# Moving the last eight conditioning columns from TensorE to VectorE, with the projection units spread anew

### What is the reference?

```python
def layer(x, c, ctx, c_ctx, ...):
    sh1, sc1, g1, sh2, sc2, g2 = split(silu(c) @ w_ada + b_ada, 6)      # w_ada: 2048 x 12288
    csh1, csc1 = the first two of split(silu(c_ctx) @ w_ada + b_ada, 6)
    h_lat = rms_norm(x) * (1 + sc1) + sh1                               # 512 x 2048
    h_ctx = rms_norm(ctx) * (1 + csc1) + csh1                           # 256 x 2048
    u, v, q, i, ff, fb, g = split(h_lat @ w_in, 7)                      # w_in: 2048 x 7168
    a = gelu(u) * (w_s @ rms_norm(gelu(v)) + b_s)                       # 8 heads of 128, chunks of 128 tokens
    b = rms_norm(forward and backward gated scans of (q, i, ff), (q, i, fb)) * silu(g)
    x = x + g1 * (concat(a, b) @ w_out)
    h = rms_norm(x) * (1 + sc2) + sh2
    x = x + g2 * (relu(h @ w_ff1) ** 2 @ w_ff2)                         # 2048 x 8192 x 2048
    return rms_norm(x)
```

### What was edited?

VectorE sums all 64 columns: 128 tiles through `ada_w` and not 112. The 16 conditioning units, their products, the two picks and the copies on VectorE are gone, with their semaphores and the row buffer. The own units that stood between gate halves are spread anew: four between two halves up to the eighth place as before, then two or three and not groups of four own or four conditioning units. The steps of the heads from head 3 on get new places, and PLAN gets new counts: with heads 0 to 7 it places 114 tiles (103 before), and 14 (9 before) fall in the values stage. The bytes that are loaded are the same. Left out of the diff are the row buffer, the semaphores, a memset and the packing of the weights on the host.

```diff
--- before.py
+++ after.py
@@ -61,7 +61,7 @@
 EARLY = 6
 ADA1_SLOTS, ADA_SLOTS = 8, 3
 
-ADA_COLUMNS, ADA_GROUPS = 56, 2
+ADA_COLUMNS = 64
 
 
 PAIR_BLOCKS = ((0, 0), (0, 1), (1, 0), (1, 1), (2, 0), (3, 0))
@@ -83,27 +83,24 @@
 
 
 
-BETWEEN = ("oooooooo", "", "oooo", "oooo", "oooo", "oooo", "oooo", "oooo", "aaaa", "oooo",
-           "aaaa", "oooo", "oooo", "oooo", "aaaa", "oooo", "aaaa", "oooo", "oooo", "oooo")
+BETWEEN = (8, 0, 4, 4, 4, 4, 4, 4, 3, 3, 2, 3, 3, 2, 3, 3, 2, 3, 3, 2)
 
 
 def stream_order():
 
-    ada = iter([("ada", c, i) for c in range(ADA_GROUPS) for i in range(8)])
     own = iter([("own", n, i) for n in range(len(OWN_GROUPS)) for i in range(8)])
     gates = iter([("gate", h, d, half) for h in range(2, HEADS) for d in ((0, 1) if h >= RASTER_HEADS else (1,)) for half in range(2)])
     order = [("pair", i) for i in range(PAIR_UNITS)]
     for between in BETWEEN:
-        order += [next(own) if what == "o" else next(ada) for what in between]
+        order += [next(own) for _ in range(between)]
         order += [gate for gate in (next(gates, None),) if gate]
-    assert next(own, None) is None and next(ada, None) is None and next(gates, None) is None
+    assert next(own, None) is None and next(gates, None) is None
     return order
 
 
 ORDER = stream_order()
 UNIT_AT = {what: u for u, what in enumerate(ORDER)}
 OWN_OF = {u: what[1:] for u, what in enumerate(ORDER) if what[0] == "own"}
-ADA_OF = {u: what[1:] for u, what in enumerate(ORDER) if what[0] == "ada"}
 GATE_OF = {u: what[1:] for u, what in enumerate(ORDER) if what[0] == "gate"}
 SPLIT = [u for u, what in enumerate(ORDER) if what[0] in ("pair", "gate")]
 SPLIT_INDEX = {u: i for i, u in enumerate(SPLIT)}
@@ -130,11 +127,11 @@
     0: [(21, 1), (21, 4), (21, 6), (22, 0), (25, 0), (26, 1), (26, 3), (26, 5)],
     1: [(30, 0), (31, 4), (31, 6), (32, 0), (35, 0), (36, 1), (36, 3), (36, 5)],
     2: [(40, 0), (41, 4), (41, 6), (42, 0), (45, 0), (46, 1), (46, 3), (46, 5)],
-    3: [(50, 0), (51, 4), (51, 6), (52, 0), (56, 0), (56, 2), (56, 5), (56, 7)],
-    4: [(65, 0), (70, 0), (71, 2), (71, 5), (72, 0), (75, 0), (76, 3), (76, 5)],
-    5: [(81, 4), (86, 5), (87, 0), (90, 0), (91, 2), (91, 5), (92, 0), (95, 0)],
-    6: [(101, 2), (106, 1), (106, 4), (106, 7), (109, 0), (111, 1), (111, 5), (111, 7)],
-    7: [(113, 0), (114, 0), (114, 1), (115, 0), (115, 1), (116, 0), (116, 1), (117, 0)],
+    3: [(51, 0), (51, 4), (51, 6), (52, 0), (55, 0), (55, 2), (55, 5), (55, 7)],
+    4: [(62, 2), (66, 0), (66, 3), (66, 6), (67, 0), (70, 0), (70, 3), (70, 5)],
+    5: [(73, 6), (77, 4), (78, 0), (81, 0), (81, 3), (81, 6), (84, 1), (84, 4)],
+    6: [(88, 4), (92, 1), (92, 4), (92, 7), (94, 0), (95, 1), (95, 5), (95, 7)],
+    7: [(97, 0), (98, 0), (98, 1), (99, 0), (99, 1), (100, 0), (100, 1), (101, 0)],
 }
 assert all(u in GATE_OF or k == 0 or u >= U_VALUES for at in STEP_AT.values() for u, k in at)
 S_FAR = STEPS
@@ -142,8 +139,8 @@
 
 
 PLAN = (
-    (7, 0, 0, (1,) * 7, 1), (0, 0, 1, (1,) * 7, 1), (0, 0, 1, (1,) * 7, 1), (0, 0, 1, (1,) * 7, 1),
-    (2, 1, 4, (1,) * 7, 0), (1, 1, 4, (1,) * 7, 1), (1, 1, 4, (1,) * 7, 1), (1, 1, 3, (2,) * 7, 0))
+    (8, 0, 1, (1,) * 7, 1), (0, 0, 2, (1,) * 7, 1), (0, 0, 2, (1,) * 7, 1), (0, 0, 2, (1,) * 7, 2),
+    (2, 1, 5, (1,) * 7, 2), (1, 1, 5, (1,) * 7, 2), (1, 1, 4, (1,) * 7, 1), (1, 1, 3, (2,) * 7, 0))
 ADA_PLAN = []
 for _h in range(HEADS):
     _at = STEP_AT[_h]
@@ -160,17 +157,6 @@
 PLACES = [key for key, n, _ in ADA_PLAN for _ in range(n)]
 
 
-def group_step(c):
-
-    end = UNIT_AT["ada", c, 7]
-    h = min(h for h in STEP_AT if STEP_AT[h][1][0] > end)
-    return h, min(i for i in range(1, STEPS) if STEP_AT[h][i][0] > end)
-
-
-ADA_STEP = {group_step(c): c for c in range(ADA_GROUPS)}
-assert all(i <= 3 for _, i in ADA_STEP)
-
-
 def next_gate(n):
 
     return min((u for u in GATE_OF if u > own_end(n)), default=None)
...
@@ -980,17 +963,6 @@
                         dve.wait_ge(c_row_ready, 4)
                     w, sums = ada_w[:, m % ADA_SLOTS], ada_sums if half else mod2_flat
                     dve.scalar_tensor_tensor(w, w, 1.0, c_row[:, half], ALU.mult, ALU.mult, accum_out=sums[:, n:n + 1]).then_inc(ada_summed, 1)
-
-            def ada2_row_kept(c):
-                dve.wait_ge(unit_used, UNIT_AT["ada", c, 7] + 1)
-                dve.tensor_copy(ada2_row[:], B_ADA[:, 0:HALF // 2]).then_inc(ada2_rows, 1)
-
-            def ada2_cols_kept(c):
-
-                dve.wait_ge(ada2_cols, c + 1)
-                at = ADA_COLUMNS + 4 * c
-                src = B_ADA[:, HALF // 2:HALF // 2 + 4].rearrange("p (i s) -> p s i", s=2)
-                dve.tensor_copy(mod2_flat[:, at:at + 4].rearrange("p (s i) -> p s i", s=2), src).then_inc(ada2_taken, 1)
 
             def gmlp_squares():
                 dve.wait_ge(vg_made, 2)
@@ -1212,10 +1184,6 @@
                     grow(h, i)
                     merge(h, i - 1)
                     ada(("level", h, i - 1))
-                    if (h, i) in ADA_STEP:
-                        ada2_row_kept(ADA_STEP[h, i])
-                    if (h, i - 3) in ADA_STEP:
-                        ada2_cols_kept(ADA_STEP[h, i - 3])
                     if h == 2 and i == 4:
                         gmlp_squares()
                     if h == 3 and i == 4:
@@ -1231,7 +1199,6 @@
                 heads_scaled(g)
 
             dve.wait_ge(ada_summed, 2 * ADA_COLUMNS)
-            dve.wait_ge(ada2_taken, ADA_GROUPS)
             step(dve.tensor_tensor(mod2_flat, mod2_flat, ada_sums[:], ALU.add))
             settled()
             step(dve.tensor_tensor(mod2_flat, mod2_flat, B2, ALU.add))
@@ -1412,8 +1379,6 @@
                 if i == 0 and h == 0:
                     pe.wait_ge(own_out, 1)
                     pe.wait_ge(gate_ready, 4)
-                if (h, i - 2) in ADA_STEP:
-                    ada2_pick(ADA_STEP[h, i - 2])
                 if i == 0 and h == RASTER_HEADS:
                     pe.wait_ge(own_out, 2)
                 q = q_t[:, h] if i == 0 else met[:, i % 2, 1]
@@ -1428,24 +1393,6 @@
                 else:
                     mm = pe.matmul(B_SCORE[0:OWN, 0:OWN], met[:, i % 2, 0], q, start=True, stop=True)
                 mm.then_inc(scores_done, 1)
-
-            def ada2_units(u, c, i):
-
-                if i == 0:
-                    pe.wait_ge(*((ada2_taken, c) if c else (vg_made, 1)))
-                for kk in range(2):
-                    for s in range(2):
-                        a, k, at = 2 * kk + s, 2 * i + kk, kk * HALF + s * HALF // 2
-                        mm = pe.matmul(B_ADA[32 * a:32 * a + 32, 0:HALF // 2], cs_row[:, k:k + 32], raw_of(u)[:, at:at + HALF // 2], start=(i == 0), stop=(i == 7))
-                return mm
-
-            def ada2_pick(c):
-                pe.wait_ge(ada2_rows, c + 1)
-                pick = PICK.rearrange("p (s c) -> p s c", c=2)[:, :, 0]
-                for i in range(2):
-                    at = HALF // 2 + 2 * i
-                    mm = pe.matmul(B_ADA[:, at:at + 2], ada2_row[:, i * P:(i + 1) * P], pick, start=True, stop=True)
-                mm.then_inc(ada2_cols, 1)
 
             def far_scores(h):
 
@@ -1544,11 +1491,7 @@
                 wait_unit(u)
                 if u == PAIR_UNITS:
                     pe.wait_ge(own_ready, KT)
-                if u in ADA_OF:
-                    at(u, 0)
-                    mm = ada2_units(u, *ADA_OF[u])
-                else:
-                    mm = own_units(u, *OWN_OF[u]) if u in OWN_OF else gate_units(u, *GATE_OF[u])
+                mm = own_units(u, *OWN_OF[u]) if u in OWN_OF else gate_units(u, *GATE_OF[u])
                 mm.then_inc(unit_used, 1)
 
             def turn_tokens(kt):
@@ -1569,8 +1512,6 @@
                 pe.wait_ge(turns_kept, kt + 1)
                 if kt == 0:
                     pe.wait_ge(s_lo_kept, 4 * (g + 1))
-                if n == 1:
-                    pe.wait_ge(ada2_taken, ADA_GROUPS)
                 if n >= 2:
                     pe.wait_ge(mixed_kept, n - 1)
                 dst = P_BANKS[n % 2][:, 0:4 * OWN]
...
```

More of the change, by code:

```diff
@@ L311, in build @@
         gates_1 = work("gates_1", 65, [P, 2 * SEQ + CTX])
-        ada2_row = work("ada2_row", 71, [P, HALF // 2])
         p_sb = work("p_sb", 71, [P, 2, 4 * OWN])
@@ L406, in build @@
         own_scaled, own_ready, spread_made, spread_done = sem("own_scaled"), sem("own_ready"), sem("spread_made"), sem("spread_done")
-        ada2_rows, ada2_cols, ada2_taken = sem("ada2_rows"), sem("ada2_cols"), sem("ada2_taken")
         turns_done, turns_kept = sem("turns_done"), sem("turns_kept")
@@ L883, in _ @@
             dve.memset(cs_row[:, KT:], 0.0).then_inc(cs_zeroed, 1)
-            step(dve.memset(ada_sums[:, ADA_COLUMNS:], 0.0))
             dve.wait_ge(const_landed, 16)
@@ L1737 @@
     w_ada2 = w_ada[:, 2 * D:]
-    by_ada = wide_units(w_ada2[:, P * ADA_COLUMNS:])
     parts = []
@@ L1743 @@
             parts.append(by_kind[kind][8 * half + what[2]][None])
```

(2 more changed lines are left out.)

### What did one profiled run look like?

How to read it: one execution, slowest core, us unless ns; L and a number is a source line. 1 busy time by engine, 2 the same in 40 slices (tenths; PEclk the granted TensorE clock), 3 DMA queues, 4 the chain that set the end, 5 groups by cost and what they waited for, 6 DMA issues and landing times.

```text
span 1063.6 us, 13956 instructions; the slowest of 8 cores (1039.9 to 1063.6 us)
## 1 busy us (share of the span) xinstructions
PE 894.2 (84%) x5736; PEld 522.7 (49%) x5736; DVE 411.9 (39%) x896; ACT 204.7 (19%) x341; POOL 93.0 (9%) x68
## 2 busy tenths in 40 slices
PE   1789998999989799879899999898777776767675
PEld 0567774676757566556789983532112111212121
DVE  5536553776785878566964201300000000000001
ACT  5322334221320132111444210110000000000000
POOL 0112331121211122111000000000000000000000
PEclk9899998999999899889899999999999999999999
DMA  9999999698979999899799999999999999999995
GB/s 267 331 318 330 318 332 310 206 300 273 285 248 312 273 281 298 273 288 290 246 285 291 280 332 323 326 331 321 336 327 331 326 328 332 325 332 323 322 336 177
DMA packets 89535, 320.85 MB, mean 302 GB/s; under 512 B 11776, under 2 KB 11904, under 8 KB 89344
## 3 DMA queue, kind: packets, MB, share of 16 engines
q1 hardware_dynamic: 74496, 265.43, 77.4%
q10 hardware_dynamic: 14976, 54.53, 16.4%
HBM read 319.40 MB, written 0.52 MB: 301 GB/s over the span
## 4 chain that ended last, share of the span: by engine, by line
DMA 48%; PE 43%; DVE 5%; issue 2%; SPq 1%; ACT 1%; DVEq 0%; ACTq 0%
DMA ring<-in_w_stream 29%; PE bank L1397 9%; DMA ada_w<-in_w_ada 9%; DMA raw<-in_w_stream 6%; DMA ada_w<-in_w_adat 4%; PE bank L1528 4%; PE bank L1529 3%; PE bank L1530 3%; PE bank L1506 3%; PE bank L1579 3%; PE bank L1563 2%; PE bank L1580 2%; PE bank L1581 2%; PE bank L1595 2%; PE bank L1320 2%
## 5 line engine op out<-in xcount | busy, mean ns | idle before, releaser
L1397 PE MATMUL bank<-ring,hid 128*64 128x512 f32 x512 | 139.8, 634 | 52.4 <-DMA ring<-in_w_stream 51.4
L982 DVE SCALAR_TENSOR_TENSOR ada_w<-ada_w,c_row 128x1024 f32<-128x1024 f32 x112 | 141.4, 1275 | 75.1 <-DMA ada_w<-in_w_adat 75.0
L1397 PE MATMUL bank<-ring,xs 128*64 128x512 f32 x512 | 127.3, 614 | 30.4 <-DMA ring<-in_w_stream 27.0
L582 POOL TENSOR_TENSOR lo<-raw,hi 128x512 fp32r<-128x512 f32 x64 | 92.8, 1470 | 398.8 <-ACT hi L613 398.8
L1528 PE MATMUL bank<-hl,hi 128*128 128x512 f32 x320 | 117.9, 368 | 0.0
L1529 PE MATMUL bank<-hl,hi 128*128 128x512 f32 x320 | 110.3, 345 | 0.0
L1530 PE MATMUL bank<-hl,lo 128*128 128x512 f32 x320 | 109.8, 343 | 0.0
L1397 PEld LDWEIGHTS bank<-ring,hid 128*64 128x64 f32 x512 | 27.1, 138 | 158.8 <-DMA ring<-in_w_stream 153.6
L1397 PEld LDWEIGHTS bank<-ring,xs 128*64 128x64 f32 x512 | 31.2, 137 | 113.5 <-DMA ring<-in_w_stream 80.7
L1256 DVE SCALAR_TENSOR_TENSOR x<-bank,mod,x 128x64 f32<-128x64 f32 x16 | 3.4, 278 | 194.2 <-PE bank L1633 194.2
L1266 DVE TENSOR_TENSOR hid<-squares 128x256 f32<-128x256 f32 x16 | 6.8, 426 | 175.2 <-ACT squares L770 175.2
(11 more groups left out here) (202 smaller groups left out, 1129.8 us busy)
## 6 DMA issues: line engine op xcount, KB each, us to landing
ring<-in_w_stream SPq DMA_DIRECT2D x288, 512.0 KB, 19.1
ada_w<-in_w_adat SPq DMA_DIRECT2D x112, 512.0 KB, 7.7
raw<-in_w_stream ACTq DMA_DIRECT2D x86, 512.0 KB, 9.4
ada_w<-in_w_ada SPq DMA_DIRECT2D x64, 512.0 KB, 14.4
raw<-in_w_gates ACTq DMA_DIRECT2D x18, 512.0 KB, 7.2
raw<-in_w_gates SPq DMA_DIRECT2D x14, 512.0 KB, 15.6
x_all<-in_xt SPq DMA_DIRECT2D x8, 768.0 KB, 15.2
early<-in_w_stream SPq DMA_DIRECT2D x6, 512.0 KB, 13.7
```

The lines of the kernel that those rows point to most:

```text
L582: pool.tensor_tensor(lo_of(u)[:, half], raw_of(u)[:, half], hi_of(u)[:, half].bitcast(F32), ALU.subtract).then_inc(lo_done, 1)
L982: dve.scalar_tensor_tensor(w, w, 1.0, c_row[:, half], ALU.mult, ALU.mult, accum_out=sums[:, n:n + 1]).then_inc(ada_summed, 1)
L1397: mm = pe.matmul(dst[half * OWN:(half + 1) * OWN, :], src[:, 2 * i + half, 0:OWN], raw_of(u)[:, half * HALF:(half + 1) * HALF], start=firs ...
```

### What were the times without the change?

| what | value |
|---|---|
| time, median of 3 runs | 1063.46 us (1058.6 to 1069.06) |
| profiled execution: time | 1065.65 us |
| profiled execution: span of the slowest core | 1063.6 us (cores 1039.9 to 1063.6) |
| TensorE busy | 894.2 us (84%) |
| VectorE busy | 411.9 us (39%) |
| DMA moved | 320.85 MB, mean 302 GB/s |
| mean granted TensorE clock, by core | 0.963 to 0.976 of full |

### What was expected?

TensorE and freed slots pace the early part, bytes the part from about 600 us. Saving 11 to 12 us, losing 3 us to VectorE waits and 1 to 2 us to the ring: 7 us less, 1056.5 us (1045 to 1069).

### Faster or slower?

New time over old: 1.0155, so slower.

The changed kernel is slower: 1081.01 us, median of 5 runs, against 1063.46 us. The ratio is 1.0155, with a 95% interval of 1.0112 to 1.0198. One of the five, of 1100.19 us, in which two cores show a granted clock of 0.917, is not in the ratio. In the profiled execution (1076.86 us) the eight cores take 1059.1 to 1075.1 us, on average 1068.1 us; before, the average was 1050.9 us.

A forecast was written before the change was run, and what follows sets the result against it.

The forecast's parts named there:

- The conditioning products leave TensorE, 8.8 us, and its other waits for stream units shrink by 2 us: TensorE, gate stage: products gone, 8.8 us plus 1.4 us waiting; 8.6 us of other stream waits shrink 2 us; saves 11 to 12 us.
- What ends the gate stage earlier moves the end by as much: Gate stage to saturated stretch: an earlier gate end starts the saturated stretch earlier and moves the end by about as much.
- the price of nothing for bytes that only change their way in: Loads: bytes are unchanged, so the sum holds no term for the conditioning weights' new way in.
- the early part: From 175 to about 600 us: paced by TensorE and by when slots come free, with bytes pacing the part after.
- 16 more tiles are 20 us of VectorE's work, which its 52 us of waits can hold: VectorE: 16 tiles of 1264 ns add 20 us, eleven among the heads; with 52 us of waits it isn't short on average.
- The five more tiles of the values stage open the ring late by 1 to 2 us: Values stage: five more tiles keep the five ring slots closed longer, SyncE's queue being in order; costs 1 to 2 us.
- TensorE waits 3 us more for VectorE: Steps of the heads: few tiles stand ahead of a step TensorE waits for; the 3.8 us wait grows by 3 us.
- The strongest way to the slower side: Column heads 4 to 7: VectorE falls 4 us behind each, ring opens 4 us later, 1071 us; no chance of its own.

### Why was the prediction wrong?

The main cause of the 1.55%: the conditioning weights of eight columns, 8.4 MB, used to come in through the stream that TensorE uses up, at places where DMA otherwise had time to spare. Now they come in as tiles for VectorE, through three slots that are loaded again only when VectorE, busy with the recurrence, has summed what is in them. SyncE's queue, which loads these tiles and behind them most of the late ring, already stood 308.6 of the 335 us from 175 to 510 us waiting for VectorE to free a slot before the change, and 309.5 us after it. From 175 to 510 us ScalarE's queue moved 8.39 MB less and SyncE's only 3.86 MB more. By 640 us the average core was 5.8 MB behind, and from there on both kernels load at the same 328 GB/s with DMA fully busy, so that the 17.5 us that 5.8 MB take go into the end; the average span grew by 17.2 us. The bytes left at 640 us give the difference of two kernels on one chip in the other traces too, to about 1 us: 9.0 MB more were in with three quarters of each sum left out than with the tile counts of before, and the average span was 27.0 us shorter; 12.0 MB fewer were left with the eight columns left out than with a stream slot given to the tiles, and it was 36.5 us shorter. The run that shows the price left the eight columns out: it was 0.9% faster than the kernel before, while the kernel with the columns on VectorE, with the same order of units and the same tiles among the heads, was 1.7% slower than the kernel before. The same bytes cost 0.9% by one way and 2.6% by the other. With the 16 tiles and without them SyncE's queue moved the same bytes from 175 to 510 us, 48.54 and 48.65 MB: the 16 tiles did not come in besides the rest, but behind it.

Point by point:

- *The conditioning products leave TensorE, 8.8 us, and its other waits for stream units shrink by 2 us.* The products went, and the waits for own units fell from 8.6 to 1.7 us in the gate stage, by more than was counted. It brought nothing: the new waits for VectorE, below, were larger, so that the values stage began at 517.5 us and not at 511.0 as before, and an earlier begin would not have helped either, for the next reason.
- *What ends the gate stage earlier moves the end by as much.* This is the step that failed, and with it the price of nothing for bytes that only change their way in. With the tile counts among the heads put back, and the new order kept, the values stage began at 492.7 us instead of 517.5 (511.0 before the change), and TensorE hardly waited for VectorE (9.6 us for keys, levels and scores together up to 510 us). The kernel was still 1.46% slower than before. And of two kernels with units and steps in the old order and no conditioning on TensorE, one with the new tile counts and one with the old, on one chip, the second began the values stage 20 us earlier (488.3 against 508.3 us on average) and ended 3 us later (1061.5 against 1058.3 us). So the saturated stretch doesn't start when TensorE is through with the gates. SyncE's queue has first to get through the tiles, the last of which was summed at 609.4 us in the changed kernel, against 591.7 us before. The prediction took the early part, read as 269 to 285 GB/s in most stretches, as paced by TensorE and by when slots come free, and the end as paced by bytes, and then reckoned in TensorE's time instead of in bytes. (The stretches of 25 us between 175 and 500 us range from 240 to 310 GB/s, and about half lie between 269 and 285.)
- *16 more tiles are 20 us of VectorE's work, which its 52 us of waits can hold.* The duration was right: 1259 ns a tile. But these waits are not free time. They are for the landing of the next tile, and each new tile brings a wait of its own: from 290 to 640 us they rose from 52.5 us for 80 tiles to 59.7 us for 95, 0.66 and 0.63 us a tile. The tiles came at the end of the line. With three quarters of each sum left out and all loads kept, the last tile came at 576.3 us and the kernel was 0.8% faster than before, so the time that VectorE takes to sum a tile is part of what sets the pace. That the number of slots does too is argued and not shown: the run with a fourth tile slot took it from the stream and was 2.7% slower than the kernel before.
- *The five more tiles of the values stage open the ring late by 1 to 2 us.* This term of the sum was mis-sized: the last tile was 17.7 us later on the slowest core and 20.5 us on average.
- *TensorE waits 3 us more for VectorE.* Also mis-sized: from 5.9 to 35.8 us, most of it for the keys of a head (18.5 us in three waits). It made the gate stage end late, but it was not the cause of the time: with the old tile counts among the heads most of these waits were gone, and the loss was not. The strongest way to the slower side that was named beforehand, VectorE late at heads 4 to 7 and 1071 us, describes these waits rightly and takes them for the cause.

The longest pieces of the changed kernel's chain of waits from 391 to 436 us show where the turnover is slow (start, length in us, what): tiles' landings and VectorE's work in turn, and no piece of TensorE.

```profile
391.80 9.68 DMA ada_w<-in_w_adat
401.50 1.25 DVE ada_w L965 x2
402.76 9.07 DMA ada_w<-in_w_adat
411.86 1.23 DVE ada_w L965 x2
418.08 2.29 DVE keys L1065
422.66 3.44 DVE ada_w L965 x6
426.12 9.66 DMA ada_w<-in_w_adat
```

In these three places a landing of 9 to 10 us follows the sum that freed the slot; the median landing of a tile from 175 to 510 us was 7.2 us. The change of queue itself does not show as a loss of bandwidth: 277 GB/s at a DMA share of 0.89 before and 263 at 0.84 after are both some 312 GB/s of busy time, so DMA was idle for longer and not slower. The Trainium skill, "DMA: Bandwidth & Descriptors", section "Issuing engines are not separate DMA queues", says that DMAs run on the same 16 engines whichever engine started them; the trace agrees, with the share at 1.00 in the late stages where nearly all loads are SyncE's (124.27 of 124.48 MB from 640 to 1020 us before the change).

What stays open: whether the five slots and SyncE's order, which keep the late ring behind the last tile, could be loosened so that the ring fills the gaps. Ring loads ahead of the last tiles were not tried. How the loss divides between VectorE's time for a sum, the number of slots and the order in SyncE's queue stays open too. The last tile alone does not set the end: on one chip it came 6 us later with the old tile counts and the new order than with the new counts and the old order (604.0 and 597.9 us on average), and the span was 1 us shorter (1057.3 and 1058.3 us), with about the same bytes in by 640 us (185.3 and 185.1 MB).

### What carries over to other kernels?

When a kernel ends in a stretch that is bound by DMA, price a change by the bytes that are in by the start of that stretch, and ask of each load which engine has to free its slot; a busy engine's idle time is no room for more tiles if it consists of waits for tiles. Work moved from one engine to another takes its weights along to the other's buffers, and few slots behind a busy engine can cost their bytes' full price, where the same bytes rode along for a quarter to a half of it. Look at what the queue of these loads waits for before the change: here it stood for 308.6 of 335 us until a slot was freed. And shorten the stage that you think sets the end before you count on it: here it ended 20 us earlier and the end came no sooner.

### What did the runs show that was not expected?

VectorE's own time for a tile, a median of 1.22 us, is small beside the 7.2 us of a landing, and yet it moved the end. With the sum cut to 0.42 us the last of 128 tiles came 33.2 us earlier than with whole sums and the counts of before among the heads (576.3 against 609.5 us), although VectorE's waits for landings grew from 83.6 to 107.2 us. And one slot of 512 KB taken from the stream cost more than the whole change: 22.3 and 9.9 us of waits of TensorE, and 2.7% over the kernel before.
